# Attention heads in pairs on TensorE, and the softmax weights scaled by GpSimd in place of VectorE

### Which function is being tuned?

```python
def context_attention(q, k, v):
    b, n, h, d = q.shape
    logits = jnp.einsum('bqhd,bkhd->bhqk', q, k).astype(jnp.float32) * d ** -0.5
    p = jax.nn.softmax(logits, axis=-1).astype(v.dtype)
    return jnp.einsum('bhqk,bkhd->bqhd', p, v).reshape(b, n, h * d)

def neighbourhood_attention(q, k, v, k_ctx, v_ctx, rpb):
    ...
    s_win = jnp.einsum('brnqhd,brnwkhd->bhrnqwk', qg, kg).astype(jnp.float32) * scale + bias[None]
    s_ctx = jnp.einsum('brnqhd,bchd->bhrnqc', qg, k_ctx).astype(jnp.float32) * scale
    ...
    logits = jnp.concatenate([s_win.reshape(s_win.shape[:5] + (n_win,)), s_ctx], axis=-1)
    p = jax.nn.softmax(logits, axis=-1).astype(v.dtype)
    ...
    o = (jnp.einsum('bhrnqwk,brnwkhd->brnqhd', p_win, vg)
         + jnp.einsum('bhrnqc,bchd->brnqhd', p_ctx, v_ctx))
```

### Which lines change?

TensorE's loop goes over pairs of items, which are two neighbouring heads of one query tile. In step p it does the two logits matmuls of pair p, then the transposes of pair p-1, then the values of pair p-2, with the calls of the two heads alternating. VectorE's loop still goes item by item; it now does only the reciprocal, and GpSimd multiplies the exponentials by it, in place. VectorE's output copy keeps its place in even steps n and its wait for the values of item n-3.

```diff
-            e["aP"] = on("aP_dve", list(range(nn)))
+            e["aR"], e["aP"] = on("aR_dve", list(range(nn))), on("aP_pool", list(range(nn)))
...
+                for m_, (qt, h) in enumerate(names_na(l)):
+                    e_ = T[:, T_E[m_ % 4], 0:CTX_LEN if qt < 2 else TOK]
+                    pool.wait_ge(e["aR"].sem, e["aR"][m_])
+                    gp.tensor_tensor(e_, e_, mx[:, m_ % 4, 3:4].broadcast_to([P, e_.shape[1]]), ALU.mult).then_inc(e["aP"].next(m_), 1)
...
-                for n_ in range(N + 3):
-                    if n_ < N:
-                        qt, h = items[n_]
...
-                        mm(bank[n_ % 4][:, 0:keys], T[hp, T_NQ + h // 2, P * qt:P * qt + P], T[hp, T_NK + h // 2, 0:keys],
-                           start=True, stop=True).then_inc(e["aS"].next(n_), 1)
-                    if 2 <= n_ <= N + 1:
-                        m_ = n_ - 2
...
+                head_rows = lambda h: slice(64 * (h % 2), 64 * (h % 2) + 64)
+                for p_ in range(N // 2 + 2):
+                    if p_ < N // 2:
+                        for n_ in (2 * p_, 2 * p_ + 1):
+                            qt, h = items[n_]
+                            keys = CTX_LEN if qt < 2 else TOK
+                            hp = head_rows(h)
+                            if n_ >= 4:
+                                pe.wait_ge(e["aE"].sem, e["aE"][n_ - 4])
+                            mm(bank[n_ % 4][:, 0:keys], T[hp, T_NQ + h // 2, P * qt:P * qt + P], T[hp, T_NK + h // 2, 0:keys],
+                               start=True, stop=True).then_inc(e["aS"].next(n_), 1)
+                    if 1 <= p_ <= N // 2:
+                        for m_ in (2 * p_ - 2, 2 * p_ - 1):
+                            qt, h = items[m_]
+                            pe.wait_ge(e["aP"].sem, e["aP"][m_])
+                            if m_ >= 2:
+                                pe.wait_ge(e["aC"].sem, e["aC"][m_ - 2])
+                            for i in range(2 if qt < 2 else 4):
+                                last = tp(bank[4 + m_ % 2][:, P * i:P * i + P], T[:, T_E[m_ % 4], P * i:P * i + P])
+                            last.then_inc(e["aT"].next(m_), 1)
+                    if p_ >= 2:
+                        m0 = 2 * p_ - 4
+                        qt = items[m0][0]
                         nk = 2 if qt < 2 else 4
...
+                        pe.wait_ge(e["aC"].sem, e["aC"][m0 + 1])
+                        if m0 >= 4:
+                            pe.wait_ge(e["aD"].sem, e["aD"][m0 // 2 - 2])
                         for i in range(nk):
...
+                            for m_ in (m0, m0 + 1):
+                                h = items[m_][1]
+                                last = mm(bank[6 + m_ // 2 % 2][head_rows(h), 0:P], T[:, T_VTOK + i, 64 * h:64 * h + 64],
+                                          T[:, T_PT + m_ % 2, P * i:P * i + P], start=(i == 0), stop=(i == nk - 1))
+                                if i == nk - 1:
+                                    last.then_inc(e["aO"].next(m_), 1)
...
                         dve.wait_ge(e["aE"].sem, e["aE"][m_])
-                        lk(ve.reciprocal(mx[:, m_ % 4, 3:4], mx[:, m_ % 4, 2:3]))
-                        ve.tensor_scalar(T[:, T_E[m_ % 4], 0:keys], T[:, T_E[m_ % 4], 0:keys], mx[:, m_ % 4, 3:4], None, ALU.mult)\
-                            .then_inc(e["aP"].next(m_), 1)
+                        if m_ >= 4:
+                            dve.wait_ge(e["aP"].sem, e["aP"][m_ - 4])
+                        ve.reciprocal(mx[:, m_ % 4, 3:4], mx[:, m_ % 4, 2:3]).then_inc(e["aR"].next(m_), 1)
                     if n_ >= 4 and n_ % 2 == 0:
                         m_ = n_ - 3
```

More of the change, by code:

```diff
@@ L952, in _ @@
                     pe.wait_ge(s_taken[b], U // 2 + 1)
-                for n_ in range(N + 3):
-                    if n_ < N:
-                        qt, h = items[n_]
[L956 to L959, removed]
-                        mm(bank[n_ % 4][:, 0:keys], T[hp, T_NQ + h // 2, P * qt:P * qt + P], T[hp, T_NK + h // 2, 0:keys],
-                           start=True, stop=True).then_inc(e["aS"].next(n_), 1)
-                    if 2 <= n_ <= N + 1:
-                        m_ = n_ - 2
-                        qt, h = items[m_]
+                head_rows = lambda h: slice(64 * (h % 2), 64 * (h % 2) + 64)
@@ L965, in _ @@
                         nk = 2 if qt < 2 else 4
-                        pe.wait_ge(e["aP"].sem, e["aP"][m_])
-                        if m_ >= 2:
-                            pe.wait_ge(e["aC"].sem, e["aC"][m_ - 2])
+                        pe.wait_ge(e["aC"].sem, e["aC"][m0 + 1])
+                        if m0 >= 4:
+                            pe.wait_ge(e["aD"].sem, e["aD"][m0 // 2 - 2])
                         for i in range(nk):
-                            last = tp(bank[4 + m_ % 2][:, P * i:P * i + P], T[:, T_E[m_ % 4], P * i:P * i + P])
```

### Where does the old version spend its time?

How to read it: one execution, slowest core, us unless ns; L and a number is a source line. 1 busy time by engine, 2 the same in 40 slices (tenths; PEclk the granted TensorE clock), 3 DMA queues, 4 the chain that set the end, 5 groups by cost and what they waited for, 6 DMA issues and landing times.

```text
span 2394.1 us, 34262 instructions
## 1 busy us (share of the span) xinstructions
PE 2081.9 (87%) x13849; PEld 1638.0 (68%) x13849; DVE 1351.7 (56%) x1907; ACT 1128.8 (47%) x1434; POOL 346.2 (14%) x372
## 2 busy tenths in 40 slices
PE   4799989899988999979999749967999897899995
PEld 3478634468866777567777638855588796677774
DVE  5731163364455555468888652173645564688884
ACT  3632154431254434437777533155422555477772
POOL 3020600003310000011111030240023000021110
PEclk9999899588999999969999969988999998799997
DMA  9944312000015664439999936422000373599994
GB/s 293 295 109 93 66 53 71 0 1 2 2 54 142 164 156 154 141 111 370 383 381 390 342 113 123 103 70 71 1 3 3 86 187 116 203 387 392 390 392 165
DMA packets 248383, 393.56 MB, mean 164 GB/s; under 512 B 8062, under 2 KB 131220, under 8 KB 248128
## 3 DMA queue, kind: packets, MB, share of 16 engines
q1 hardware_dynamic: 232512, 339.76, 44.6%
q0 software_dynamic: 14720, 48.78, 5.8%
q10 hardware_dynamic: 1024, 3.22, 0.4%
HBM read 370.63 MB, written 21.10 MB: 164 GB/s over the span
## 4 chain that ended last, share of the span: by engine, by line
PE 63%; DMA 13%; DVE 11%; ACT 7%; issue 4%; POOL 0%; ACTq 0%; DVEq 0%; POOLq 0%; SPq 0%
PE bank L811 31%; DMA W<-in_moe_w_gate_dram 8%; PE bank L795 3%; DVE W_R L2159 2%; PE bank L1266 2%; PE bank L960 2%; PE bank L981 2%; PE bank L1268 2%; PE bank L1267 2%; PE bank L1060 2%; PE bank L1065 2%; DMA T<-h_rows,slot_tok 1%; DMA W<-in_w_ada_dram 1%; PE bank L869 1%; DMA W<-in_moe_w_up_dram 1%
## 5 line engine op out<-in xcount | busy, mean ns | idle before, releaser
L811 PE MATMUL bank<-T_R 128*128 128x512 f32 (+1 forms) x1792 | 526.4, 360 | 52.0 <-DVE T_R L1803 28.1
L2159 DVE TENSOR_TENSOR W_R<-W,T_R 128x2048 fp32r<-128x2048 f32 x192 | 430.9, 2284 | 16.6 <-ACT T_R L1661 15.1
L1661 ACT ACTIVATE T_R<-W 128x2048 fp32r<-128x2048 f32 x192 | 367.4, 1918 | 140.7 <-DMA W<-in_moe_w_down_dram 59.8
L811 PEld LDWEIGHTS bank<-T_R 128*128 128x128 f32 x1792 | 334.5, 196 | 104.6 <-issue 35.8
L811 PE MATMUL bank<-T_R,W_R 128*128 128x512 f32 (+1 forms) x1088 | 386.6, 355 | 0.0
L811 PEld LDWEIGHTS bank<-T_R,W_R 128*128 128x128 f32 x1088 | 212.4, 195 | 25.5
L795 PE MATMUL bank<-C,T 128*128 128x128 f32 (+2 forms) x779 | 131.1, 308 | 110.1 <-DVE T L2294 32.3
L1810 DVE TENSOR_TENSOR W_R<-W,T_R 128x1024 fp32r<-128x1024 f32 x136 | 162.9, 1221 | 112.4 <-ACT T_R L1602 111.4
L1266 PE MATMUL bank<-T_R 128*128 128x512 f32 x512 | 206.6, 404 | 19.5 <-DVE W_R L2159 19.5
L795 PEld LDWEIGHTS bank<-C,T 128*128 128x128 f32 (+2 forms) x779 | 98.3, 159 | 169.4 <-issue 38.7
L1772 DVE TENSOR_TENSOR W_R<-W,T_R 128x2048 fp32r<-128x2048 f32 x48 | 109.5, 2287 | 165.2 <-ACT T_R L1409 165.1
(11 more groups left out here) (271 smaller groups left out, 3377.2 us busy)
## 6 DMA issues: line engine op xcount, KB each, us to landing
W<-in_w_in_dram SPq DMA_DIRECT2D x64, 1024.0 KB, 10.5
W<-in_moe_w_gate_dram SPq DMA_DIRECT2D x64, 1024.0 KB, 8.8
W<-in_moe_w_up_dram SPq DMA_DIRECT2D x64, 1024.0 KB, 8.5
W<-in_moe_w_down_dram SPq DMA_DIRECT2D x64, 1024.0 KB, 7.8
W<-in_w_ada_dram SPq DMA_DIRECT2D x48, 1024.0 KB, 10.5
y_rows<-T POOLq DMA_DIRECT2D x32, 512.0 KB, 6.5
W<-in_w_out_dram SPq DMA_DIRECT2D x8, 1024.0 KB, 5.6
W<-in_w_branch_na_dram SPq DMA_DIRECT2D x4, 1024.0 KB, 4.9
```

The source lines that it names most:

```text
L811: last = mm(bank[b][:, TOK - w_:TOK], a_, r_, start=(k == 0), stop=(k == n - 1))
L1661: sc.activation(flat(hi_exp(C_, q)), flat(w_view(C_, 4)), ACT.Copy).then_inc(s_hi, 1)
L2159: ve.tensor_tensor(flat(lo_view(C_, 4)), flat(w_view(C_, 4)), flat(hi_exp(C_, q)), ALU.subtract).then_inc(s_lo, 1)
```

### How long did it take before?

| what | value |
|---|---|
| time, median of 3 runs | 2397.23 us (2393.17 to 2399.19) |
| the profiled execution: its time, its span | 2395.94 us, 2394.1 us |
| TensorE, VectorE, ScalarE, GpSimd busy | 87%, 56%, 47%, 14% |
| share of the chain that ended last: L960, L981 | 2% each |
| first and last start of L1959 (both layers) | 439.1 us, 1722.9 us |
| granted clock 432 to 470 us, 470 to 516 us (layer 0) | 0.62, 0.76 |
| granted clock 1673 to 1728 us (layer 1) | 0.93 |
| GpSimd busy in those three stretches | 0 us |

### Faster or slower?

Run time went up by 0.60%.

The changed kernel took 2411.5 us (median of 5 runs, 2407.9 to 2413.9) against 2396.73 us for the kernel before in the same comparison: a ratio of 1.0060, 95% interval 1.0045 to 1.0074, so it is 14.8 us slower. The profiled execution has a span of 2409.6 us, 15.5 us more than before.

What follows compares the result with a forecast made beforehand. TensorE bounds attention before; after, a ring of waits through VectorE's output copy. Layer 1 +11 to 17 us, layer 0 some -4 and +9, deeper pipeline 1 or 2 in each layer: +22 us, 2419 us, range 2403 to 2440.

Steps and rivals of the forecast that it cites:

- A new ring of waits forms: Layer 1 attention: VectorE's output copy waits for values behind transposes needing its latest reciprocal and GpSimd's product; 6.7 to 7.4 us a pair.
- The values of the pair 1.4 to 2.2 us: TensorE's values matmuls for both heads of a pair, one term of the forecast turn in full clock: 1.4 to 2.2 us.
- Smaller terms: VectorE's parts of one turn: copy 0.4 us; bias, maximum and negative 1.4 us an item; reciprocals 0.15 and 0.2 us.
- the forecast ring: One turn through VectorE's output copy, GpSimd's product and TensorE's transposes and values: 6.7 to 7.4 us a pair against 5.32.
- In full clock: Layer 1 attention: every term of the turn was reckoned at TensorE's full clock, giving 6.7 to 7.4 us a pair.
- only as a risk: TensorE: more is lost if its idle time keeps its clock low; no size given.
- The forecast of 11 to 17 us for this stage: Layer 1 attention: eight pairs at 6.7 to 7.4 us against 5.32 take 11 to 17 us more.
- Layer 0: 4 us less for the eight pairs over 256 keys: Layer 0 attention: 256-key pairs about 5 us against 5.6; early 512-key pairs break even, later five or six lose 1.7 each.
- 1 to 2 us for the pipeline: Attention in each layer: the deeper pipeline adds 1 or 2 us.
- GpSimd's product at 1.04 us: Attention: GpSimd does in about 1.04 us the multiplication that took VectorE 0.49 us; 1.1 us in the turn with its semaphore.
- The strongest case on the other side: Attention: the ring is misread, overlap is full, a pair takes about 4 us at full clock, kernel 2378 us; faster 0.06.

### Why was the prediction right, and where it wasn't?

The main cause of the measured loss: with TensorE in pairs and VectorE by single items, one pair of heads becomes a closed ring of waits, and TensorE, idle in it, also drops from full towards half clock. In layer 1 a pair over 512 keys took 7.22 to 7.74 us at a granted clock of 0.62, against 5.32 us at 0.99 before. The measured loss took both, and two runs show the two halves. With VectorE's loop turned into pairs as well, so that no reciprocal stands behind a maximum of the next pair, a pair took 4.41 us and the kernel 2362.28 us, 32.5 us less than before the change, with GpSimd's product unchanged; part of that came from a higher clock in layer 0 (0.96 against 0.59 between 433 and 480 us). With throwaway transposes in TensorE's idle time and the ring left as it was, the granted clock was 1.00, a pair took 5.93 us, and the kernel 2389.17 us, 6.1 us less than before. Of the 13.8 us that layer 1's attention lost, 9.7 us came back with the clock, and 4.1 us are the ring at a clock like before's (0.93 over the stage in both).

Point by point:

- Direction and time. 2419 us with a range of 2403 to 2440 was forecast, and slower with a chance of 0.86; it took 2411.5 us. The loss was forecast as 22 us and is 14.8 us. But the forecast reckoned with full clock in layer 1, and with the clock kept full by the throwaway transposes the same ring gave 6.1 us less than before, not more. (Some of that is a clock in layer 0 above that of the kernel before, 0.99 against 0.69 between 480 and 500 us.) The measured loss hangs on the fall of the clock, which the forecast did not price; so the right direction was partly luck.
- "A new ring of waits forms", through VectorE's output copy, which waits for values behind the product of the item whose reciprocal VectorE has just written. Right in kind: the copy sat idle 4.26 us in a turn, at full clock this ring closes the turn, and it also closed a later turn of the changed kernel, of 7.22 us, in which the clock changed. But it isn't the only ring, and not the one that ended last in a turn wholly in half clock. That one leads from the pair's logits through the maximum of its first item to the reciprocal of the item before; VectorE waited 0.41 us for those logits even after the copy. With the copy put two steps later a turn in half clock stayed at 7.72 us, and the kernel took 2405.31 us, 10.6 us more than before the change against 14.8 us.
- "The values of the pair 1.4 to 2.2 us" at full clock. This term was too large. They took 1.09 us, the time of one head, and 1.17 us with the start of the copy behind them: the two heads overlap completely, and so do their logits (1.13 us for two). Smaller terms were too large as well: the copy held VectorE 0.21 us, not 0.4, and bias, maximum and negative of an item 1.26 us, not 1.4, twice in a turn. At full clock the forecast ring is 5.93 us, as measured once the clock was kept full, not 6.7 to 7.4 us; of the difference 0.2 to 1.0 us are the values, and some 0.5 us the other terms.
- "In full clock" for all of layer 1. This failed, the other way, and is why the 6.7 to 7.4 us came near to the measured 7.22 to 7.74 us: the clock was at 0.62. The forecast named it only as a risk, without a price. Its price is 1.3 to 1.8 us a turn (7.22 to 7.74 against 5.93 us). In layer 1 the stage grew by 13.8 us, from 47.7 to 61.5 us. The forecast of 11 to 17 us for this stage held by two errors that cancel, which is luck.
- Layer 0: 4 us less for the eight pairs over 256 keys, 9 us more for the later ones, and 1 to 2 us for the pipeline. Measured from first logits to the recurrence, the stage grew by 3.6 us. The 256-key pairs gained twice what was forecast (4.44 against 5.62 us a pair, 9.4 us for eight, both at half clock), with the heads' logits and values overlapping completely; the 512-key pairs lost more, and the clock was lower in them: 0.75 against 1.00 between 500 and 529 us.
- GpSimd's product at 1.04 us, judged by a like operation: measured 1.039 us. Its part was seen as one term of the ring, and that is what it is. Alone, without the pairs, it cost 3.5 us (ratio 1.0019, 1.0004 to 1.0033). The pairs alone, with the product on VectorE, cost 7.1 us (ratio 1.0031, 1.0010 to 1.0052). Together they cost 14.8 us (1.0045 to 1.0074); whether that is more than the sum of the two lies within the intervals. In a turn at full clock the place of the product matters little: 5.79 us with it on VectorE, 5.93 us with it on GpSimd and the throwaway transposes.
- The strongest case on the other side, a full overlap and about 4 us a pair, with 2378 us: the overlap is full, and when the ring was cut a pair took 4.41 us and the kernel 2362.28 us. The order of VectorE's work kept the changed kernel from it.

Left open: how much of layer 0's and layer 1's difference in the whole time is taken up in the mixture of experts between them (3.5 us in the one pair of traces), what a full clock would bring to the kernel with the output copy put two steps later, and why the clock is where it is. The throwaway transposes show that filling TensorE's idle time brought it back in layer 1. But in layer 0 of the kernel before it was 0.63 from 470 to 500 us with TensorE busy throughout, and with VectorE in pairs it was 0.96 between 433 and 480 us with idle time in each turn.

### What carries over to other kernels?

When one engine's loop is regrouped, write down for one turn what every other engine does between two of its waits, in program order, and follow it until it comes back to its start: a turn can't be shorter than that ring, whatever the engines' busy times. If one engine goes by pairs, try the engines in its ring by pairs as well; here that was the difference between 14.8 us lost and 32.5 us won, a higher clock in layer 0 included. And when a change makes TensorE idle inside a turn, price the turn at both of its clocks, since a wait can cost twice: here the ring by itself cost layer 1 4.1 us, and the clock that fell with it 9.7 us.

### What did the runs show of the hardware?

- Two float32 matmuls from different row halves (64 rows by 128 columns, 512 columns streamed) took 1.13 us for two heads and 1.12 us for one. Two on different column halves (128 rows by 64 columns) took 1.09 us for two and 1.09 us for one, although each head streams its own 128-row operand. In half clock it was 2.08 us for two heads' logits and 2.07 us for one's.
- Throwaway transposes held TensorE's clock up. With 12 of them for each pair over 512 keys the granted clock was 1.00 between 1690 and 1720 us, without them 0.62, and the kernel got 21 us faster by doing more. The Trainium skill, page "TensorE: Matmul & The Clock Gate", Part 4 on transposes, states that the full clock does not engage for transpose mode. The trace doesn't say in which mode these transposes ran; here the clock was full with them and not without, 1.00 against 0.62, and the measurement decides for this kernel.
- The clock fell in the middle of a stage, between turns of the same work and the same waits: with the output copy put two steps later, a turn of 5.44 us at full clock with 2.12 us of idle time was followed by one with as much idle time in which the values took 1.66 us, and the next logits took 2.08 us.
- A busy TensorE is not always at full clock: in layer 0 of the kernel before it was busy 30.00 of 30 us from 470 to 500 us at a granted clock of 0.63, and one head's logits over 512 keys took 2.07 us there, against 1.12 us from 494.79 us on.
- The same product, by an instruction of its own on each engine, took 1.04 us on GpSimd and 0.49 us on VectorE (128x512 float32 with one factor for each row).
